# Where a two-layer hybrid attention and expert kernel issues its first attention scores

## What was changed

TensorE issues the scores of pair 0 ahead of projection unit 11, and those of pair 1 behind the first transposes of `attend`. VectorE takes both maxima of pair 0 ahead of the square sums of unit 11. ScalarE takes both exponentials ahead of the copies of unit 11. The sums and the spread of the layer norm move one unit forward, one more tap runs ahead of the units, and the modulation pieces from number 13 on move forward by a step, one of them by three.

```diff
-        beside = 2 if n == 9 else 0 if n in (14, 15, 21) else 1
+        beside = 2 if n in (8, 9) else 0 if n in (14, 15, 20, 21) else 1
...
-        LN_MEAN, LN_VAR = 7, 9
-        TAPS_EARLY = 24
+        LN_MEAN, LN_VAR = 6, 8
+        TAPS_EARLY = 25
...
-            def attention(layer):
-                units = units_of(layer)
-                pairs = len(units) // 2
+            def first_scores(layer):
+
                 pe.wait_ge(qkT_ready, QKV_UNITS * layer + NT)
                 pe.wait_ge(ln_centred, 3 * layer + 3)
                 if layer == 0:
                     pe.wait_ge(mod_ready, 3)
                     pe.wait_ge(mod_rows, 12 * DEPTH)
-                scores(layer, 0, units)
+                scores(layer, 0, units_of(layer))
+
+            def attention(layer):
+                units = units_of(layer)
+                pairs = len(units) // 2
                 pe.wait_ge(qkT_ready, QKV_UNITS * layer + QKV_UNITS - 1)
                 for pair in range(pairs):
-                    if pair + 1 < pairs:
-                        scores(layer, pair + 1, units)
-                    attend(layer, 2 * pair, units[2 * pair])
+                    if pair == 0:
+                        attend(layer, 0, units[0])
+                        scores(layer, 1, units)
+                    else:
+                        if pair + 1 < pairs:
+                            scores(layer, pair + 1, units)
+                        attend(layer, 2 * pair, units[2 * pair])
...
+                        if n == QKV_UNITS - 1:
+                            first_scores(layer)
                         qkv_projection(layer, n)
...
+                    if u == QKV_UNITS - 1:
+                        for v in range(2):
+                            unit_max(layer, v, units_of(layer)[v])
                     if layer == 0 or u >= QKV_AHEAD:
                         square_sums(layer, u)
-                        if u == QKV_UNITS - 1:
-                            unit_max(layer, 0, units_of(layer)[0])
                         rotate(layer, u)
-                        if u == QKV_UNITS - 1:
-                            unit_max(layer, 1, units_of(layer)[1])
...
                 units = units_of(layer)
-                ac.wait_ge(rows_in, 32)
                 ac.wait_ge(qkv_psum, QKV_UNITS * layer + QKV_UNITS)
-                for u in (0, 1):
-                    unit_exp(layer, u, units[u])
...
                     if kind == "qkv":
+                        if n == QKV_UNITS - 1:
+                            ac.wait_ge(rows_in, 32)
+                            ac.wait_ge(qkv_psum, QKV_UNITS * layer + n)
+                            for u in range(2):
+                                unit_exp(layer, u, units_of(layer)[u])
                         qkv_copies(layer, n)
```

## The computation

```python
xa_b, xa_c, xa_x, xb_u, xq_g, xk_g, xv_g, xq_w, xk_w, xv_w = split_proj(hx @ w_in[l])
q_g = apply_rope(rms_norm(heads(xq_g), qn_c_g[l]), cos, sin)
k_g = apply_rope(rms_norm(heads(xk_g), kn_c_g[l]), cos, sin)
# scores, softmax and weighted values of one block of 128 queries
s = jnp.einsum('bqhgd,bkhd->bhgqk', qi, kk).astype(jnp.float32) * (Dh ** -0.5)
p = jax.nn.softmax(s, axis=-1).astype(vv.dtype)
o = jnp.einsum('bhgqk,bkhd->bqhgd', p, vv)
# the convolution module
g = u_b[..., :W_CF] * jax.nn.sigmoid(u_b[..., W_CF:])
g = dwconv(g, conv_b_w) + conv_b_b            # 31 taps
y_b = jax.nn.silu(layer_norm(g, ln_g, ln_b))
x = x + g1 * (jnp.concatenate([ya, yb, o_g, o_w], axis=-1) @ w_out[l])
```

## Where the time went without the edit

| what | value |
|---|---|
| time, median of 3 (lowest to highest) | 1848.43 us (1845.48 to 1853.57) |
| profiled execution: time, span | 1855.04 us, 1853.4 us |
| busy share of the span: TensorE, VectorE, ScalarE | 88%, 35%, 17% |
| chain that ended last: TensorE, DMA, VectorE, ScalarE | 64%, 27%, 6%, 2% |

### One profiled run, no edit

The page is one execution under the profiler, slowest core; times in us unless marked ns, Lnnn a source line. Parts: engine busy times, 40 slices in busy tenths (PEclk is TensorE's granted clock), DMA queues, the critical chain, the costliest instruction groups (busy, mean ns, idle before and its releaser), DMA issues.

```text
span 1853.4 us, 26970 instructions
## 1 busy us (share of the span) xinstructions
PE 1623.5 (88%) x9852; PEld 945.8 (51%) x9853; DVE 644.2 (35%) x1619; ACT 310.5 (17%) x709; POOL 219.7 (12%) x348
## 2 busy tenths in 40 slices
PE   5999998999689899999896899899869979787784
PEld 3545446744456556665453444575546546344442
DVE  2094645533632222222122776552531111111113
ACT  4111115731200000000000401472300000000000
POOL 0000000000012122222121000000012112111111
PEclk9999999999879999999999899999879999999997
DMA  9459146011659999899998702202559999999995
GB/s 378 175 206 380 68 190 279 2 69 68 238 228 426 426 424 427 335 425 425 426 426 338 294 0 106 122 2 79 204 246 426 425 426 425 426 427 425 426 425 208
DMA packets 55000, 530.68 MB, mean 286 GB/s; under 512 B 12056, under 2 KB 12728, under 8 KB 25504
## 3 DMA queue, kind: packets, MB, share of 16 engines
q1 hardware_dynamic: 37760, 492.28, 63.4%
q0 software_dynamic: 14432, 27.15, 3.9%
q10 hardware_dynamic: 2752, 10.49, 1.5%
HBM read 520.87 MB, written 26.28 MB: 295 GB/s over the span
## 4 chain that ended last, share of the span: by engine, by line
PE 64%; DMA 27%; DVE 6%; ACT 2%; issue 1%; ACTq 0%; SPq 0%; POOLq 0%; POOL 0%; DVEq 0%
PE ps L903 24%; DMA ring<-in_e_down_dram 13%; DMA ring<-in_e_up_dram 11%; PE ps L630 9%; PE ps L663 7%; PE ps L849 7%; PE ps L709 3%; PE ps L757 3%; PE ps L580 3%; PE ps L778 2%; DMA r<-y_dram 1%; PE ps L891 1%; PE ps L940 1%; DVE r L1530 1%; PE ps L602 1%
## 5 line engine op out<-in xcount | busy, mean ns | idle before, releaser
L903 PE MATMUL ps<-ring,r 128*64 128x256 f32 (+1 forms) x3888 | 536.3, 431 | 70.7 <-DMA ring<-in_e_up_dram 34.3
L903 PEld LDWEIGHTS ps<-ring,r 128*64 128x64 f32 x3888 | 312.4, 139 | 278.9 <-issue 132.6
L903 PE MATMUL ps<-r 128*64 128x256 f32 (+1 forms) x1768 | 242.9, 428 | 30.6 <-DMA r<-in_e_up_dram 14.6
L1527 DVE TENSOR_TENSOR r<-r,ps 128x128 f32<-128x128 f32 x142 | 34.5, 285 | 542.8 <-PE ps L903 542.8
L903 PEld LDWEIGHTS ps<-r 128*64 128x64 f32 x1768 | 142.7, 138 | 122.7 <-issue 55.7
L630 PE MATMUL ps<-r,ring 128*128 128x512 f32 (+1 forms) x480 | 176.8, 527 | 3.7 <-ACT r L1664 2.1
L663 PE MATMUL ps<-ring,r 128*128 128x512 f32 (+1 forms) x384 | 158.3, 567 | 0.0
L849 PE MATMUL ps<-ring,r 128*128 128x512 f32 x320 | 141.7, 602 | 0.8 <-DVE r L1295 0.8
L630 PEld LDWEIGHTS ps<-r,ring 128*128 128x128 f32 x480 | 90.7, 191 | 91.3 <-issue 80.0
L1547 DVE TENSOR_TENSOR r<-ps,r 128x512 f32<-128x512 f32 x71 | 49.1, 692 | 210.9 <-PE ps L903 210.9
L1831 ACT ACTIVATE r<-ps 128x256 f32<-128x256 f32 x71 | 27.3, 384 | 547.9 <-PE ps L903 547.9
(11 more groups left out here) (202 smaller groups left out, 1301.6 us busy)
## 6 DMA issues: line engine op xcount, KB each, us to landing
ring<-in_e_up_dram SPq DMA_DIRECT2D x44, 2048.0 KB, 35.2
ring<-in_e_down_dram SPq DMA_DIRECT2D x44, 2048.0 KB, 35.5
ring<-in_e_gate_dram SPq DMA_DIRECT2D x43, 2048.0 KB, 33.0
ring<-in_w_mod_dram SPq DMA_DIRECT2D x24, 2048.0 KB, 17.6
r<-in_e_gate_dram SPq DMA_DIRECT2D x20, 2048.0 KB, 35.9
r<-in_e_up_dram SPq DMA_DIRECT2D x20, 2048.0 KB, 38.3
r<-in_e_down_dram SPq DMA_DIRECT2D x20, 2048.0 KB, 38.4
ring<-in_w_in_dram SPq DMA_DIRECT2D x8, 2048.0 KB, 20.7
```

What stands on the lines that cost most here:

```text
L903: mm = pe.matmul(ps[g * B:(g + 1) * B, bank, 0:width], x, w[:, k, g * width:(g + 1) * width], start=(k == first), stop=(k == last), tile_p ...
```

## On the chip

Run time went up by 0.52%.

The changed kernel takes 1860.63 us (median of 8 runs, 1857.51 to 1863.86), the kernel before 1849.07 us (median of 8, 1845.48 to 1854.70). The ratio is 1.0052 with a 95% interval of 1.0036 to 1.0068: slower by half a per cent, or 9.6 us (6.7 to 12.6). The two medians of these runs are 11.6 us apart, within that interval. The profiled execution took 1859.68 us.

A forecast was written before the change was run, and what follows sets the result against it. TensorE is nearly always busy from attention's start to the output projection, so entry delays reach the end. Losses of 4.8 us (layer 0), 4 us (layer 1) and 1 us per layer make about 11 us: 1859 us, 8 in 10 between 1851 and 1866.

The forecast's parts named there:

- the exponentials would not be hidden: Attention entry, layer 0: maxima wait behind the store of unit 10, so table load and first exponential come near 295.3 us.
- the first transposes of attention would still come 0.7 us sooner: Attention entry, layer 0: `attend`, which started at 296.12 us before, gains about 0.7 us.
- the loss of layer 0 up to the third pair's scores: Attention entry, layer 0: third pair's scores start at about 304.2 us instead of 299.42, 4.8 us lost.
- Two terms of the sum: Layer 0: second pair's scores move from 292.04 to about 299.5 us; then scores 1.6, maxima 2.1, sums and copy 1.
- The 4 us for layer 1: Attention entry, layer 1: same pattern with a shorter last unit, estimated loss 4 us against 1196.86.
- 1 us a layer for matmuls at TensorE's lower clock: Attention entries: longer gaps stretch the slow matmuls (2.49 us for eight) by another 1 us per layer.
- The strongest rival: Both layers: slow matmuls run fast again, returning over 2 us each after a loss nearer 8; about 1852 us; within 0.5%: 0.37.
- clock term: Attention entries: the 1 us per layer added for slow matmuls stretched by longer gaps.
- The earlier layer norm, tap and modulation pieces: Outside the attention entry order: earlier layer norm and extra tap only fill idle time, worth nothing.

## Afterwards

### Why the prediction was right, and where its parts were off

The main cause of the measured slowdown is that the change puts the second pair's scores behind the first pair's exponentials, by two queues at once: on ScalarE unit 11's copies and root wait behind both exponentials, and on TensorE the second scores wait behind the first transposes. The exponentials themselves come late, because their maxima stand behind a store that waits for the last projection. The second pair's scores start 9.6 us after the last projection instead of 4.1 in layer 0, and 8.5 instead of 3.5 in layer 1; the 4.1 and the 3.5 still hold the first pair's scores, which the change has put in front of the projection. With both orders put back and all else left changed, the kernel took 1851.17 us beside 1851.44 us for the kernel before (ratio 1.0003); with the change as made the ratio is 1.0052. Either order put back alone left 1.0044 and 1.0047, because the other queue still held the scores.

Point by point:

- The forecast was that the exponentials would not be hidden, because VectorE's maxima stand behind the store of unit 10, and that store needs transposes which TensorE issues behind projection 11. Right: in layer 0 the table load of the exponentials came at 290.4 us, after 9.77 us of idle time on ScalarE and 3 us behind the projection. With the maxima put ahead of that store alone, the ratio fell from 1.0052 to 1.0016, and in layer 0 the first exponential ran beneath the projection. The forecast that the first transposes of attention would still come 0.7 us sooner held too: in layer 0 they start 5.8 us behind the projection, which the first scores put off by 1.5 us, against 8.2 us before, so 0.9 us sooner. The Trainium skill (PSUM — Partial Sum Buffer, Engine vs sequencer instructions) says that the queues of ScalarE and VectorE are strictly first in, first out, and that matmuls start in program order. The trace agrees: the first scores were done at 280.1 us, and VectorE stood idle for 5.33 us before it copied unit 10 and took their maximum at 288.1.
- The forecast put the loss of layer 0 up to the third pair's scores at 4.8 us. Counted from each kernel's first convolution (43.5 and 42.1 us), these scores start 4.9 us later (302.91 - 42.1 against 299.42 - 43.5), but that the two agree is luck. Two terms of the sum were off by about as much, one each way: the second pair's scores came 6.0 us later where 7.5 had been forecast, and from them to the third pair's it took 6.3 us where 4.7 had been forecast, because the second pair's scores ran in 2.93 us instead of 1.57. The first of the two is short because of something that the change does not touch: in a stretch ahead of the entry, with the same matmuls and no gap, the kernel before took 13.5 us at a granted clock of 0.87 and the kernel after 11.8 us at 1.00. Counted from the last projection, the third pair's scores start 15.9 us behind it instead of 11.5; with the 1.5 us of first scores in front of it the loss is 5.9 us.
- The 4 us for layer 1 were too few. Counted from the end of its convolutions (1119.0 and 1120.2 us) the same scores start 6.65 us later. Behind the last projection 3.8 us are lost (14.35 against 10.55), about as forecast. The step left out the way to that projection: the first scores waited 0.74 us for the layer norm's scaling, the transposes before them 0.53 us for a rotation, and with these and the scores' own 1.57 us the transposes behind projection 11 came 2.85 us later, where they gained nothing in return.
- The forecast added 1 us a layer for matmuls at TensorE's lower clock. In part this is there: the second pair's scores ran 1.4 us longer in each layer (2.93 instead of 1.57), which the losses of 5.9 and 6.65 us already hold. Behind them no such cost shows: from the third pair's scores to the output projection each layer took 2.2 us less in the profiled execution of the change than in that of the kernel before (89.8 against 92.0 us, and 69.4 against 71.6). The strongest rival that the forecast named was that slow matmuls run fast again in the new order. It is not shown either. With the layer norm, tap and modulation moved and the order at the entry left as it was, the same stretches took 90.1 and 69.4 us. So those 2.2 us differ from one profiled execution to another without the new order, and what decides them is open.
- The sum: 4.9 + 6.65 - 2 x 2.2 is 7.1 us up to the output projection of layer 1. The two profiled executions as wholes are 4.6 us apart (1859.68 against 1855.04 us): the one of the change began its convolutions 1.4 us sooner and lost 1.1 us less behind that projection. The profiled execution of the kernel before was slower than any of its eight timed runs (1845.48 to 1854.70 us), so the size goes by the times: 9.6 us by the ratio (6.7 to 12.6). With its clock term the forecast had 5.8 and 5 us for the two entries, where the counts above give 5.9 and 6.65, 12.5 us without the 2.2 us a layer. So the forecast of about 11 us, 1859 us, had the right mechanism, but that it came so near to the measured 1860.63 us is in part luck: layer 1 was 1.65 us too low, and the clock moves one execution against another by more than that. Whether the slowdown is over 0.5%, to which the forecast gave 0.59, the interval of 1.0036 to 1.0068 leaves open.
- The earlier layer norm, tap and modulation pieces were said to be worth nothing. No worth and no cost shows in the times: alone they gave a ratio of 0.9998 (0.9980 to 1.0016).

### What to carry to other kernels

To start a stage early, follow its product to the next engine's program: if an older instruction there waits for something that comes late, the early start gains little or nothing, and whatever was moved behind the stage pays for it. Where two chains ran side by side (the softmax of one pair, the last unit on its way to the next pair), check every queue in which the new order puts one behind the other. A null result from undoing one link does not clear it while another link holds the same work; undo them together. And where two totals agree, compare their terms: here 4.8 and 4.9 us agreed because two errors of about 1.5 us cancelled.

### What the runs showed of the hardware that was not expected

TensorE's clock fell at other places in the two profiled executions. These are stretches of the kernel before: window, length, busy time of TensorE, its weight loads, VectorE, ScalarE and GpSimd, then the granted clock (1.00 is 2.4 GHz, 0.50 is 1.2 GHz; a value between is a mean of the two):

```profile
292.00:298.00 6.00, 2.79 (x22) 2.21 (x22) 4.75 (x12) 4.12 (x7) 0.00 (x0) 0.94 1.02 431
298.00:304.00 6.00, 6.00 (x25) 4.51 (x25) 1.40 (x3) 2.42 (x5) 0.00 (x0) 0.50 1.01 434
```

The same of the kernel after:

```profile
292.00:298.00 6.00, 2.86 (x12) 2.32 (x14) 2.00 (x6) 5.65 (x10) 0.00 (x0) 0.50 1.00 423
298.00:303.00 5.00, 3.78 (x19) 2.59 (x18) 2.96 (x8) 1.06 (x3) 0.00 (x0) 0.58 1.03 439
303.00:309.00 6.00, 6.00 (x55) 4.74 (x55) 2.31 (x7) 4.60 (x9) 0.00 (x0) 1.00 1.00 426
```

Before, TensorE was busy 2.79 of 6 us, and the lower level then covered 6 us in which it had no gap at all. After, it had idled 5.29 us, and the lower level fell into a stretch that was half idle anyway; when the dense stretch began at 303 us the clock was at 1.00. The Trainium skill (TensorE: Matmul & The Clock Gate, What's actually happening) says that the lower level is the default and that activity releases it; a fall behind a half-idle stretch agrees. But the order of the work does not by itself decide the fall. At layer 1's entry the kernel before, and the kernel with only the layer norm, tap and modulation moved, have the same order and the same busy times behind the second pair's scores; the clock fell in the first,

```profile
1190.00:1196.00 6.00, 2.95 (x22) 2.34 (x22) 3.81 (x10) 4.69 (x8) 0.00 (x0) 0.92 0.49 208
1196.00:1202.00 6.00, 6.00 (x30) 4.51 (x30) 1.89 (x6) 2.37 (x6) 0.00 (x0) 0.52 0.00 0
```

and stayed up in the second:

```profile
1183.17:1189.17 6.00, 2.95 (x25) 2.34 (x24) 3.81 (x10) 4.69 (x8) 0.00 (x0) 1.00 0.27 115
1189.17:1195.17 6.00, 6.00 (x57) 4.84 (x56) 2.31 (x7) 4.65 (x11) 0.00 (x0) 1.00 0.01 1
```

No run here moved the clock alone, so why the level fell or returned when it did is open.

One profiled execution says little about 0.5%. The one with the layer norm, tap and modulation moves alone had a span of 1841.7 us, 11.7 us under the kernel before, while the times of the two agree within 0.2%. Some of it is again the clock. Ahead of layer 0's entry stands a stretch of the same 60 matmul records without a gap, in all of these kernels: it took 13.5 us in the kernel before, 11.8 us in the change and 15.1 us in the kernel with both orders back.

```profile
263.50:277.00 13.50, 13.50 (x60) 6.66 (x59) 4.27 (x12) 1.81 (x5) 1.10 (x2) 0.87 0.01 2
255.40:267.20 11.80, 11.80 (x60) 6.49 (x59) 4.27 (x12) 1.81 (x5) 1.10 (x2) 1.00 0.01 2
256.60:271.70 15.10, 15.10 (x60) 7.53 (x59) 4.26 (x12) 1.81 (x5) 1.10 (x2) 0.77 0.01 2
```

In the kernel before the clock was also low as the output projection of layer 0 began,

```profile
391.00:395.00 4.00, 3.61 (x5) 1.55 (x6) 0.29 (x1) 0.00 (x0) 0.31 (x1) 0.50 0.53 176
```

and in the other it was not:

```profile
387.00:391.00 4.00, 3.87 (x9) 1.82 (x10) 0.07 (x1) 0.00 (x0) 0.12 (x1) 1.00 0.61 192
```

A change of ScalarE's function table took 1.28 us and hardly more: in the kernel after, the load at 294.12 us follows a square that ended at 294.11, and the root follows it at 295.42. The Trainium skill (ScalarE: Activation LUTs, What ACT_TABLE_LOAD costs) adds a drain of 1.38 us to a load of 1.28 us; the load agrees, and the drain does not show here.
